# First projection block in plain fp32 from undivided weights, and the gate chain and convolutions moved in VectorE's order

**Profile.** The page is one execution under the profiler, slowest core; times in us unless marked ns, Lnnn a source line. Parts: engine busy times, 40 slices in busy tenths (PEclk is TensorE's granted clock), DMA queues, the critical chain, the costliest instruction groups (busy, mean ns, idle before and its releaser), DMA issues.

```text
span 1370.8 us, 16800 instructions
## 1 busy us (share of the span) xinstructions
PE 1313.9 (96%) x6908; PEld 694.5 (51%) x6908; DVE 417.3 (30%) x769; ACT 359.1 (26%) x563; POOL 28.4 (2%) x69
## 2 busy tenths in 40 slices
PE   8899999999999999999999999999999999999996
PEld 7799989999888333333333333333333333333332
DVE  5744565666543211211121112111121111121112
ACT  4556556764543111111111111111111111111101
POOL 1000000000020000000000000000000000000000
PEclk9899999999999999999999999999999999999998
DMA  8253543544677899999999999999999999999994
GB/s 273 75 184 125 182 146 142 185 175 143 230 275 327 369 429 427 428 427 429 428 428 428 428 428 428 428 428 428 428 428 428 428 428 429 428 428 428 429 426 203
DMA packets 63549, 470.92 MB, mean 344 GB/s; under 512 B 6645, under 2 KB 6862, under 8 KB 38670
## 3 DMA queue, kind: packets, MB, share of 16 engines
q1 hardware_dynamic: 61980, 469.54, 83.0%
q0 software_dynamic: 320, 0.66, 0.1%
q10 hardware_dynamic: 1202, 0.08, 0.1%
HBM read 469.21 MB, written 1.05 MB: 343 GB/s over the span
## 4 chain that ended last, share of the span: by engine, by line
PE 68%; DMA 26%; DVE 3%; ACT 2%; issue 1%; SPq 0%; DVEq 0%; ACTq 0%
DMA ring<-in_w_gu 26%; PE bank L1290 21%; PE bank L1576 19%; PE bank L1622 12%; PE bank L1508 3%; PE bank L1525 2%; PE bank L1423 2%; PE bank L1325 1%; PE bank L1517 1%; PE bank L1612 1%; PE bank L1569 1%; DVE halves L866 1%; PE bank L1603 1%; ACT halves L602 1%; PE bank L1442 1%
## 5 line engine op out<-in xcount | busy, mean ns | idle before, releaser
L1576 PE MATMUL bank<-ring,mat 128*64 128x512 f32 x2048 | 459.7, 597 | 23.1 <-DMA ring<-in_w_gu 22.8
L1576 PEld LDWEIGHTS bank<-ring,mat 128*64 128x64 f32 x2048 | 138.8, 137 | 323.5 <-issue 267.7
L1290 PE MATMUL bank<-hi,halves 128*128 128x256 f32 x1280 | 235.0, 284 | 2.7 <-DVE lo L890 1.7
L1622 PE MATMUL bank<-ring,work_t 128*64 128x512 f32 x1024 | 229.3, 601 | 0.7 <-ACT work_t L801 0.7
L795 ACT ACTIVATE work<-work 128x512 f32<-128x512 f32 x32 | 20.1, 629 | 715.0 <-DVE work L1173 715.0
L1290 PEld LDWEIGHTS bank<-hi,halves 128*128 128x128 f32 x1280 | 201.2, 192 | 4.0 <-DVE lo L890 2.7
L1290 PE MATMUL bank<-lo,halves 128*128 128x256 f32 x640 | 181.0, 283 | 0.0
L1173 DVE TENSOR_SCALAR work<-bank 128x512 f32<-128x512 f32 x32 | 22.1, 692 | 455.3 <-PE bank L1576 455.3
L866 DVE TENSOR_TENSOR halves<-raw,halves 128x2048 fp32r<-128x2048 f32 x56 | 126.4, 2289 | 57.9 <-ACT halves L602 57.9
L1622 PEld LDWEIGHTS bank<-ring,work_t 128*64 128x64 f32 x1024 | 72.1, 138 | 134.7 <-issue 131.3
L1290 PEld LDWEIGHTS bank<-lo,halves 128*128 128x128 f32 x640 | 122.7, 192 | 0.0
(11 more groups left out here) (252 smaller groups left out, 878.0 us busy)
## 6 DMA issues: line engine op xcount, KB each, us to landing
ring<-in_w_gu SPq DMA_DIRECT2D x127, 2048.0 KB, 39.5
ring<-in_w_dn SPq DMA_DIRECT2D x63, 2048.0 KB, 39.6
raw<-in_w_in SPq DMA_DIRECT2D x16, 2048.0 KB, 8.0
raw<-in_wkv_x SPq DMA_DIRECT2D x4, 2048.0 KB, 8.6
raw<-in_w_branch_m SPq DMA_DIRECT2D x2, 2048.0 KB, 7.8
raw<-in_w_branch_d SPq DMA_DIRECT2D x2, 2048.0 KB, 7.8
raw<-in_w_out SPq DMA_DIRECT2D x2, 2048.0 KB, 7.7
raw<-in_wq_x SPq DMA_DIRECT2D x2, 2048.0 KB, 9.2
```

The source lines that it names most:

```text
L1290: last = pe.matmul(out, still(a, kk), moving(b, kk), start=kk + a + b == 0, stop=kk == KC - 1 and a == 1)
L1576: last = pe.matmul(dst[half * CAP:(half + 1) * CAP, :], xg[:, 2 * j + k, :], ring[:, slots[j], c:c + HALF], start=False, stop=j + k == 4, ...
L1622: last = pe.matmul(dst[half * CAP:(half + 1) * CAP, 0:cols.stop - cols.start], work_t[:, c * P + h * CAP:c * P + (h + 1) * CAP], ring[:, s ...
```

**Timings so far.**

| | before |
|---|---|
| time, median of 3 (range) | 1372.62 us (1371.34 to 1372.93) |
| time of the profiled execution | 1372.53 us |
| its span | 1370.8 us |
| TensorE busy | 1313.9 us (96%) |
| VectorE busy | 417.3 us (30%) |
| ScalarE busy | 359.1 us (26%) |
| granted TensorE clock, 14.00 to 21.00 us | 0.77 |
| granted TensorE clock, 21.00 to 40.00 us | 1.00 |
| granted TensorE clock, 52.40 to 57.00 us | 0.50 |
| TensorE busy, 94 to 400 us | 299.23 of 306.00 us |
| DMA share and rate, 440 to 1370 us | 0.98, 418 GB/s |

**Reference program.**

```python
def rmsnorm(x, g):
    xf = x.astype(jnp.float32)
    y = xf * lax.rsqrt(jnp.mean(xf * xf, axis=-1, keepdims=True) + EPS)
    return (y * g.astype(jnp.float32)).astype(x.dtype)

def causal_conv(x, w):
    S = x.shape[1]
    xp = jnp.pad(x, ((0, 0), (CONV_W - 1, 0), (0, 0)))
    return sum(w[j] * xp[:, j:j + S] for j in range(CONV_W))

def mlstm_chunkwise(q, k, v, i_pre, f_pre):
    """Stabilised mLSTM, chunkwise-parallel. q,k (B,S,H,DK), v (B,S,H,DV), gates (B,S,H)."""
...
    fc = jax.nn.log_sigmoid(f_pre.astype(f32)).reshape(B, NC, L, H).transpose(1, 0, 3, 2)
...

def hybrid_mixer(h, w_in, conv_w, b_if, m_gain, lam_p, d_gain, w_bm, w_bd, b_gate, w_out, lam_init):
    B, S, _ = h.shape
    z = h @ w_in
    qm, km, vm, om, ifm, qd, kd, vd, gates = jnp.split(z, IN_SPLITS, axis=-1)
    qk = jax.nn.silu(causal_conv(jnp.concatenate([qm, km], axis=-1), conv_w))
    qm, km = qk[..., :M_QK], qk[..., M_QK:]
    hm = mlstm_chunkwise(qm.reshape(B, S, M_HEADS, M_DK), km.reshape(B, S, M_HEADS, M_DK),
                         vm.reshape(B, S, M_HEADS, M_DV),
                         ifm[..., :M_HEADS] + b_if[:M_HEADS], ifm[..., M_HEADS:] + b_if[M_HEADS:])
    hm = jax.nn.sigmoid(om) * rmsnorm(hm, m_gain).reshape(B, S, M_V)
    branch_m = hm @ w_bm
    lp = lam_p.astype(jnp.float32)
    lam = jnp.exp(jnp.sum(lp[0] * lp[1])) - jnp.exp(jnp.sum(lp[2] * lp[3])) + lam_init
    hd = diff_attention(qd.reshape(B, S, D_HEADS, 2, D_DH), kd.reshape(B, S, D_HEADS, 2, D_DH),
                        vd.reshape(B, S, D_HEADS, 2 * D_DH), lam, d_gain, lam_init)
    branch_d = hd.reshape(B, S, D_V) @ w_bd
    g = jax.nn.sigmoid(gates + b_gate)
    return (g[..., :D_MODEL] * branch_m + g[..., D_MODEL:] * branch_d) @ w_out

def cross_attention(h, memn, wq, wkv, wo):
...
def moe(h, w_r, b_r, w_gu, b_gu, w_dn, b_dn):
...
def reference(x, mem, norm_mix, w_in, conv_w, b_if, mlstm_gain, diff_lambda, diff_gain,
              w_branch_m, w_branch_d, b_gate, w_out, norm_xattn, norm_mem, wq_x, wkv_x, wo_x,
              norm_ffn, w_router, b_router, w_gu, b_gu, w_dn, b_dn, norm_final):
...
        x = x + hybrid_mixer(rmsnorm(x, norm_mix[l]), w_in[l], conv_w[l], b_if[l], mlstm_gain[l],
                             diff_lambda[l], diff_gain[l], w_branch_m[l], w_branch_d[l], b_gate[l],
                             w_out[l], lam_init)
        x = x + cross_attention(rmsnorm(x, norm_xattn[l]), rmsnorm(mem, norm_mem[l]),
                                wq_x[l], wkv_x[l], wo_x[l])
        x = x + moe(rmsnorm(x, norm_ffn[l]), w_router[l], b_router[l], w_gu[l], b_gu[l],
                    w_dn[l], b_dn[l])
    return rmsnorm(x, norm_final)
```

**Change tried.** The weights of the first block (qm) are no longer split: they are loaded in two pieces to slot 8 of the ring, and TensorE multiplies them in plain fp32, one matmul for each piece of 128 x 128 and all 256 tokens, with the transposed x in fp32 (XF). x is loaded and normalised in two token tiles, and is halved from XF once for the later blocks (`halve`). The wait of TensorE for all small inputs and constants is divided: the gain of the first norm has a semaphore of its own, and so have the other vectors and the gate weights. The filler matmuls ahead of the start become 6 and 6, and the 8 behind the transposes go. In the list of steps, `gates` is parted from `gate_chain`; the chain stands behind the second vm block, `gates2` behind the first om block, and the steps of the mLSTM move back with it. The convolution of qm stands behind the split of the km block, and that of km behind the splits of the two vm blocks. The diff leaves out the renamed semaphores and the shifted counts.

```diff
--- before.py
+++ after.py
@@ -40,6 +40,7 @@
 KC = D // P
 BLK = 512
 SLOTS = 10
+FIRST = 8
 EXPERT_BLOCKS = 6
 GROUP = 5
 EPS = 1e-6
@@ -92,9 +93,9 @@
 
 
 ORDER = numbered("""
-    normx split split vectors xT split split qm split split lambda gates km gates2 split split vm
-    mls split split vm mls split split om mlo mls mlo split split om mls mlo split split qd mlo
-    split split qd mlnorm split split kd hmT split split kd dfs split split dfa vd dft dfs dfa dfo
+    normx normx vectors xT halve wif split split qm gates split split split split km split split
+    vm lambda gate_chain split split vm om gates2 mls split split om mls mlo split split qd mls mlo
+    split split qd mls mlo split split kd mlo mlnorm split split kd hmT dfs split split dfa vd dft dfs dfa dfo
     split split vd dft dfs split dfo split dfa gm dft dfs dfa dfo split split gm dft split dfs dfo
     dfa bm split dft dfs dfa dfo split split bm dft dfs dfa dfo normmem split split gd dft dfs dfa
     dfo split split gd dft memT split dfo dfnorm split kx hdT split split split kx split split bd
...
@@ -202,8 +204,7 @@
         chunk_mask = sb("chunk_mask", [P, 3, P])
         slot_no = sb("slot_no", [P, 2 * CAP])
 
-        head_row = QD[0:M_HEADS, 0:M_HEADS * P].rearrange("h (j p) -> h j p", p=P)
-        vec_rows = QD[0:NVEC, M_HEADS * P:(M_HEADS + 1) * P]
+        vec_rows = VM[0:NVEC, M_HEADS * P:(M_HEADS + 1) * P]
         vec = sb("vec", [P, NVEC])
         w_if = sb("w_if", [P, KC * 2 * M_HEADS])
 
@@ -219,12 +220,13 @@
         fin_gain = sb("fin_gain", [P, D])
         head_squares = fin_gain[:, 0:T].rearrange("p (t d) -> p t d", t=TT)
         stat = sb("stat", [P, 64])
-        gate = OM[0:M_HEADS, :].rearrange("h (j t) -> h j t", t=T)
+        gate = QD[0:M_HEADS, :].rearrange("h (j t) -> h j t", t=T)
         a_em = sb("a_em", [P, TT, 2 * M_HEADS])
         m_all = GM[:, 0:M_HEADS * T].rearrange("p (h t) -> p h t", t=T)
         decay = GM[:, D:D + 6 * P].rearrange("p (b n) -> p b n", b=2)
         work = sb("work", [P, 4, BLK])
         work_t = sb("work_t", [P, BLK])
+        head_row = work_t[0:M_HEADS, :].rearrange("h (j p) -> h j p", p=P)
         X2T = work[:, :, :].rearrange("p a n -> p (a n)")
         squares = work[:, :, :].rearrange("p (t a) n -> p t (a n)", t=TT)
         bgu = at("bgu", [P, D], MATS + 8 * MAT_BYTES + MAT_BYTES // 2, f32r)
...
@@ -330,7 +334,11 @@
 
         def wait_split(eng, n, h=1):
 
-            eng.wait_ge(split_made, 2 * n + h + 1)
+            eng.wait_ge(split_made, 2 * (n - 1) + h + 1)
+
+        def turn_of(n):
+
+            return (n + 1) // 2
 
         def block_done(eng, n):
 
@@ -366,7 +374,8 @@
         def _(sp):
             sources = {"kx": (wkv_x[0], 0), "vx": (wkv_x[0], D), "bm": (w_branch_m[0], 0), "bd": (w_branch_d[0], 0),
                        "out": (w_out[0], 0), "qx": (wq_x[0], 0), "wo": (wo_x[0], 0)}
-            sp.dma_start(nat(RES), x[0].rearrange("(t p) d -> p t d", p=P)).then_inc(x_in, 16)
+            for t in range(TT):
+                sp.dma_start(nat(RES)[:, t, :], x[0, t * P:(t + 1) * P, :]).then_inc(x_in[t], 16)
             def small_inputs():
 
                 sp.dma_start(ffn_gain[:, :].rearrange("p (j k) -> p j k", k=2),
@@ -377,13 +386,18 @@
                              .to_broadcast([P, 4 * D_DH])).then_inc(small_in, 16)
                 sp.dma_start(w_r[:, :, :], w_router[0].rearrange("(k p) n -> p k n", p=P)).then_inc(small_in, 16)
                 sp.dma_start(b_r[:, :], b_router.to_broadcast([P, E])).then_inc(small_in, 16)
+            for h in range(2):
+                rows, cols = slice(h * D // 2, (h + 1) * D // 2), slice(h * KC * BLK // 2, (h + 1) * KC * BLK // 2)
+                sp.dma_start(ring[:, FIRST, cols].rearrange("p (k n) -> p k n", n=BLK),
+                             w_in[0][rows, COL["qm"]:COL["qm"] + BLK].rearrange("(k p) n -> p k n", p=P)
+                             ).then_inc(first_in[h], 16)
+            small_inputs()
             for n, (step, k) in enumerate(BLOCKS):
+                if n == 0:
+                    continue
                 w, c = sources[step] if step in sources else (w_in[0], COL[step])
                 c += k * BLK
-                if n == 1:
-                    small_inputs()
-                    sp.wait_ge(small_in, 16 * N_SMALL)
-                if n >= 2:
+                if n >= 3:
                     wait_split(sp, n - 2)
                 sp.dma_start(raw[:, n % 2, :].rearrange("p (k n) -> p k n", k=KC),
                              w[:, c:c + BLK].rearrange("(k p) n -> p k n", p=P)).then_inc(w_loaded[n % 2], 16)
...
@@ -573,9 +584,11 @@
                     src = mlstm_gain[0].rearrange("h (r p) -> (h r) p", p=P)
                 else:
                     src = conv_w[0].rearrange("j (r p) -> (j r) p", p=P)
-                small(vec_rows[VCOL[name]:VCOL[name] + n, :], src)
-            small(w_if[:, :].rearrange("p (k n) -> p k n", k=KC),
-                  w_in[0][:, IF_COL:IF_COL + 2 * M_HEADS].rearrange("(k p) n -> p k n", p=P))
+                act.dma_start(vec_rows[VCOL[name]:VCOL[name] + n, :], src).then_inc(
+                    gain_in if name == "norm_mix" else vec_in, 16)
+            act.dma_start(w_if[:, :].rearrange("p (k n) -> p k n", k=KC),
+                          w_in[0][:, IF_COL:IF_COL + 2 * M_HEADS].rearrange("(k p) n -> p k n", p=P)).then_inc(w_if_in, 16)
+
             def root_mean_square(step, k, src, tiles=range(TT), junk=squares):
 
                 c = NORM_COL[step]
@@ -595,8 +608,8 @@
             def split(n, h):
 
                 if h == 0:
-                    act.wait_ge(w_loaded[n % 2], 16 * (n // 2 + 1))
-                    if n >= 2:
+                    act.wait_ge(w_loaded[n % 2], 16 * turn_of(n))
+                    if n >= 3:
                         block_done(act, n - 2)
                 cols = slice(h * KC * BLK // 2, (h + 1) * KC * BLK // 2)
                 act.activation(halves[:, n % 2, 0, cols], raw[:, n % 2, cols], ACT.Copy).then_inc(hi_made, 1)
@@ -661,18 +674,25 @@
                 act.activation(b_raw, nat(H2)[:, t, :], ACT.Square, accum_out=stat[:, 4 + t:5 + t]).then_inc(norm_sq, 1)
 
             for step, k in ORDER:
-                if step == "vectors":
-                    act.wait_ge(vec_cols, 1)
+                if step == "wif":
+                    act.wait_ge(w_if_in, 16)
+                    act.wait_ge(consts_done, CONSTS)
                     act.activation(w_if_used[:, 0], w_if[:, :].rearrange("p (c n) -> p c n", n=M_HEADS),
                                    ACT.Copy).then_inc(w_if_hi, 1)
                 elif step == "lambda":
+                    act.wait_ge(vec_cols, 2)
                     act.wait_ge(lam_sum, 2)
                     act.activation(lam_s[:, 2:4], lam_s[:, 0:2], ACT.Exp).then_inc(lam_exp, 1)
                 elif step == "normx":
-                    act.wait_ge(x_in, 16)
-                    root_mean_square(step, k, RES)
+                    act.wait_ge(x_in[k], 16)
+                    root_mean_square(step, k, RES, [k])
+                elif step == "halve":
+                    for h in range(2):
+                        wait_evacuated(act, TILE["xT", 0] + 2 * h + 1)
+                        cols = slice(h * D, (h + 1) * D)
+                        act.activation(XT[0][:, cols], XF[:, cols], ACT.Copy).then_inc(x_hi, 1)
                 elif step == "split":
-                    split(*divmod(k, 2))
+                    split(k // 2 + 1, k % 2)
                 elif step == "normmem":
                     act.wait_ge(mem_in, 16)
                     root_mean_square(step, k, MEMN, junk=nat(mat[3]))
...
@@ -702,7 +722,7 @@
                     act.activation(stat[:, 12:14], stat[:, 12:14], ACT.Sqrt).then_inc(norm_std, 1)
                 elif step in ("qm", "km"):
                     conv_sigmoid(step)
-                elif step == "gates":
+                elif step == "gate_chain":
                     act.wait_ge(f_abs, 1)
                     link(act.activation(gate[:, 2, :], gate[:, 2, :], ACT.Exp, scale=-1.0))
                     act.activation(gate[:, 2, :], gate[:, 2, :], ACT.Ln, bias=1.0).then_inc(f_ln, 1)
...
@@ -999,20 +1019,17 @@
 
             for step, k in ORDER:
                 if step == "vectors":
-                    dve.wait_ge(small_in, 16 * N_SMALL)
+                    dve.wait_ge(vec_ready, 1)
+                    dve.tensor_copy(vec[:, 0:KC], A[3][:, 0:KC]).then_inc(vec_cols, 1)
+                elif step == "wif":
                     dve.wait_ge(consts_done, CONSTS)
-                    dve.wait_ge(vec_ready, 1)
-
-                    link(dve.tensor_copy(vec[:, :], A[3][:, 0:NVEC]))
-                    v = vec[:, VCOL["diff_gain"]:VCOL["diff_gain"] + 1]
-                    dve.tensor_scalar(v, v, 1.0 - LAM_INIT, None, ALU.mult).then_inc(vec_cols, 1)
                     dve.wait_ge(w_if_hi, 1)
```

(100 more changed lines are left out.)

**Estimate beforehand.** The prediction took TensorE to bound the first 82 us and nearly every stage from there up to the experts; 8.5 - 2.5 + 9.8 - 2.5 - 1.5 = 11.8 us less gave 1360.8 us, range 1356.5 to 1366.0.

**Effect.** Change in run time: -0.26%.

| | before | changed |
|---|---|---|
| time, median | 1372.76 us | 1369.24 us |
| range | 1371.34 to 1375.43 us (20 executions) | 1367.63 to 1370.29 us (20 executions) |
| profiled execution, time and span | 1372.53 and 1370.8 us | 1369.70 and 1368.0 us |

The ratio of changed to before is 0.9974, with a 95% interval of 0.9968 to 0.9980. The change makes the kernel 3.5 us faster; the forecast was 11.8 us and its range ended at 1366.0 us.

What follows compares the result with a forecast made beforehand.

Steps and rivals of the forecast that it cites:

- The sign: Whole kernel: predicted faster with chance 0.94, same 0.03, slower 0.03.
- the head: Start of the kernel through the first block: 8.5 us gained by an earlier start, 2.5 us lost in plain fp32.
- TensorE starts its first block at 11.5 to 13 us: First block's matmuls: start at 12.5 us likely instead of 20.99, without the small-load wait and filler; 8.5 us gained.
- The block in plain fp32 costs 14.5 us instead of 11.92: First block on TensorE: 64 instructions at 3.62 / 16 us each, 14.5 us, so 2.5 us more.
- The gate chain's idle time and the slow clock behind it go, 9.8 us: Around gates2: the 5.31 us idle goes, gates2 falls from 3.78 to 1.8, first vm block speeds up; together 9.8 us.
- Two new waits, of 2.5 us for a bank of km and of 1.5 us for ScalarE's copies: Second vm block waits 2.5 us for km's bank; the first mls, right behind gates2, waits 1.5 us for ScalarE.
- So the kernel leads by 11.8: Sum of all terms: 8.5 - 2.5 + 9.8 - 2.5 - 1.5 = 11.8 us less, so 1360.8.
- From there nearly every stage is TensorE's, so the lead reaches the end whole: After the first 82 us, up to the experts: TensorE bounds nearly every stage, so the head's saving reaches the end whole.
- The strongest way to be slower: a low clock in the first block: Gaps before the first block lower TensorE's clock: 29 us instead of 14.5, about 1375 us in all; slower had 0.03.

**Why the prediction was wrong.**

The prediction said that the change would save 11.8 us; it saved 3.5 (1372.76 to 1369.24 us, ratio 0.9974, 0.9968 to 0.9980). The sign was right, and so was the head, within 1.3 us. One step failed, and it took more than two thirds of the gain.

**The main cause.** The change moves the mLSTM steps back by one or two blocks to get the gate chain off the path. With them moves the step that evacuates the transposed hm (8.1 us on VectorE), from ahead of kd1 (the second block of kd) to behind it, right before the first head of the differential attention. VectorE then has in a row: the evacuation (151.0 to 159.2 us), its part of the scores, a wait for ScalarE, two splits of a block needed only later (4.5 us), and the attention weights, ready at 170.6. All but the evacuation stood there before. TensorE has one block to do meanwhile, the first of vd, instead of two; it ends at 164.4 and waits 6.29 us, where the kernel before waited 0.49. In the traces of the two kernels that evacuate ahead of kd1, the one before and one with the new head and the old order, VectorE began on the scores 0.97 us behind TensorE's part of them; in the four that evacuate behind kd1, with either head, it was 6.92 to 6.93 us. Those 5.96 us are what the lead lost in the wait. Behind the wait the granted clock was 0.50 for 6.3 us where it was 1.00, and the same work took 2.94 us more. With the two splits alone put behind the attention weights, the kernel took 1360.38 us, 8.9 less than the changed one: VectorE's row was shorter by the splits, TensorE's wait there was gone although the evacuation stayed, and the clock stayed at 1.00.

Point by point:

- *TensorE starts its first block at 11.5 to 13 us.* Right: 11.57, against 20.99, which gives 9.4 us. Of these, 4.5 are the earlier start of the transposes (9.40 against 13.87), which no longer wait for the last small load, and 3.7 the dropped filler; most of the rest is that the sixteen transposes of x take 1.91 us where they took 3.46. No run takes these apart.
- *The block in plain fp32 costs 14.5 us instead of 11.92.* Right within 0.5: 14.05. The price was worked out from filler matmuls of the same shape.
- *The gate chain's idle time and the slow clock behind it go, 9.8 us.* Right: no wait stands before the broadcast of the gates, which takes 1.92 us where it took 3.78.
- *Two new waits, of 2.5 us for a bank of km and of 1.5 us for ScalarE's copies.* Right: 2.10 and 1.34. Left out was the slower clock behind them: 24.30 us for matmuls that take 22.56 elsewhere in this kernel, and 13.00 for a block that took 11.51, 3.2 us together.
- *So the kernel leads by 11.8.* At the first scores of the differential attention it led by 12.7 us. That this came so near was in part luck: the 3.2 us left out were more than made up by 1.3 us more from the head than forecast and by three short waits of the old order (0.74, 0.90 and 0.69 us) that went as well.
- *From there nearly every stage is TensorE's, so the lead reaches the end whole.* This step failed. That TensorE was busy for 299 of the 306 us from 94 to 400 us held for the order of before, in which each long piece of VectorE's work stood beside a block. The change altered that order up to the first attention head, and the prediction didn't follow VectorE's queue past the broadcast of the gates. The lead fell from 12.7 to 6.8 us in the wait, and to 3.8 at the slower clock. Past that point the assumption was right again: 3.8 us at the second head's transposes, 3.8 at the router's logits, and 3.5 at the end.
- *The strongest way to be slower: a low clock in the first block.* It didn't come: the granted clock was 1.00 in that block, and 0.97 over the first 60 us.

The lost 3 us at the clock are a price of idling: with 14 filler matmuls in the wait and nothing else altered, the clock stayed at 1.00, the stretch between the first two heads' transposes took 13.03 us instead of 15.97, and the kernel took 1366.99 us. The Trainium skill, "TensorE: Matmul & The Clock Gate", section "What's actually happening", says that the throttled state is the default and activity releases it; by that rule a long wait can cost more than its length, and the trace agrees with 0.50 behind 6.29 us without work and 1.00 behind the same time filled. The Trainium skill, "TensorE: Matmul & The Clock Gate", opening table, says that ScalarE and VectorE take their queues strictly in order, which is why a split needed later holds up attention weights needed now; the trace agrees, since VectorE stood idle up to 164.30, when the split could begin, and started the attention weights at 168.71 with their input ready at 162.5.

The two halves of the change aren't additive. The faster head alone took 1371.93 us (ratio 0.9991, 0.9982 to 1.0001): TensorE was 7.1 us earlier through the first block and then waited 11.2 us instead of 5.3 for a gate chain that had hardly moved, and what was left of the gain isn't clear of the noise. The new order alone took 1377.15 us (ratio 1.0032, 1.0018 to 1.0046), slower than before, since its gain in the first 100 us was smaller than what it lost at the first attention head. Together they took 3.5 us less than before and 7.9 less than the order alone: with the gate chain off the path, the 7.3 us that the head gains by the end of the first block count.

Open: the changed kernel with only the hm evacuation put back ahead of kd1 wasn't tried; that the evacuation makes the wait rests on the traces above, in which its place changed along with the rest of the order. The kernel with the splits moved was 7.5 us ahead of the changed one at the logits and 8.9 us in the medians; its four executions spread over 5.7 us. In the six traces the time behind the logits' start lay between 931.4 and 935.3 us, and what sets it isn't known, so that differences of 1 to 3 us between a lead at the logits and one at the end aren't explained.

**What to carry to other kernels.**

When steps of one engine's queue are moved, follow that queue to the first place where the old and the new order agree again, and at each place ask what the other engine has to do meanwhile; a high busy share of the stage in the old order doesn't carry over to the new one. Work that is needed a block later (here the splits) belongs behind work that TensorE waits for now. A gain ahead of a chain on another engine is worth little until that chain is moved (1.0 us by the medians was left of 7.1 here), so price such parts together.

**What the runs showed of the hardware.**

A wait on TensorE cost more than its length: 6.29 us idle came with 2.94 us more in slower matmuls behind it, 9.2 in all. Filling it with matmuls of no use took the second part away (0.50 to 1.00 in the granted clock right behind it). The forecast had counted such a price for the old wait for the gate chain (4.5 us behind 5.31 idle), but none behind the waits that the new order makes. Short waits went either way: behind 2.10 us (the changed kernel) and 2.21 us (with the splits moved) before the second vm block the clock was 0.65 and 0.66 over 53 to 57 us, and behind 1.93 us (with the filler) and 2.19 us (the new order alone) it was 1.00 over the same 4 us of work. What decides between them the runs don't show.
